# Gated recurrence: products and direction sums issued by GpSimd instead of VectorE

### Which function is being tuned?

```python
def rglru_coeffs(u, w_a, b_a, w_i, b_i, lam):
    ub = u.reshape(B, T, N_LRU_BLOCKS, LRU_BLOCK_W)
    r = jax.nn.sigmoid(jnp.einsum('btnk,nkj->btnj', ub, w_a).reshape(B, T, W) + b_a)
    i = jax.nn.sigmoid(jnp.einsum('btnk,nkj->btnj', ub, w_i).reshape(B, T, W) + b_i)
    log_a = -LRU_C * jax.nn.softplus(-lam) * r
    a = jnp.exp(log_a)
    bx = jnp.sqrt(-jnp.expm1(2 * log_a)) * (i * u)
    return a, bx

# for each direction d: scan h = a*h + bx over the context, then over x from its last state
y_x = (jax.nn.gelu(h_x @ w_gate) * (rec_x[0] + rec_x[1])) @ w_out
```

### What does the change do?

The products of input gate and u (`gated`) go from VectorE to GpSimd, ahead of the squares of the same pair: groups 0 and 1, then the sum of both directions and its product with the gelu gate for the pair before (`both_ways`), then groups 2 and 3. For the last pair the sum stays on VectorE. The low halves `Gl` of the first eight tiles are formed after the scans of pair 3, which is one product group earlier in VectorE's order than before. The three counts of `stay` go from 12, 4, 32 to 2, 0, 18.

```diff
@@ TensorE
                 if j > 1:
-                    stay((1, 0, 0)[j - 2], (12, 4, 32)[j - 2])
+                    stay((1, 0, 0)[j - 2], (2, 0, 18)[j - 2])
                 gates(j)
@@ VectorE
-            def gated(j):
-                for d, m in groups:
-                    g = 2 * d + m
-                    if (j, g) == (4, 3):
-                        E.wait_ge("g.hi", 2)
-                        tt(Gl[:, 0:8, :], L_g[:, 0:8, :], f32(Gh[:, 0:8, :]), ALU.subtract).then_inc(sems["g.lo"], 1)
-                    E.wait_ge("lw.read", 8 * j + 2 * g + 2)
-                    E.wait_ge("lr.read", 2 * j + m + 1)
-                    E.mark(tt(slots[3 * g + 2], slots[3 * g + 2], L_u[:, j % 2, m, :], ALU.mult), "iu")
...
-                    if d:
+                    if d and j == 4:
                         xx = slots[3 * m + 1][:, 0:256]
                         E.wait_ge("scan", E.n["scan"])
                         E.step(tt(xx, xx, O[:, 0:256], ALU.add))
                         E.wait_ge("lg.read", jt // 2 + 1)
                         own()
-                        E.mark(tt(L_g[:, jt, :], L_g[:, jt, :], xx, ALU.mult), "gg")
+                        tt(L_g[:, jt, :], L_g[:, jt, :], xx, ALU.mult).then_inc(sems["gg"], 1)
...
-            gated(0)
...
-                gated(j + 1)
+                if j == 3:
+                    E.wait_ge("g.hi", 2)
+                    tt(Gl[:, 0:8, :], L_g[:, 0:8, :], f32(Gh[:, 0:8, :]), ALU.subtract).then_inc(sems["g.lo"], 1)
@@ GpSimd
+            def gated(j, g):
+                E.wait_ge("lw.read", 8 * j + 2 * g + 2)
+                E.wait_ge("lr.read", 2 * j + g % 2 + 1)
+                e.tensor_tensor(slots[3 * g + 2], slots[3 * g + 2], L_u[:, j % 2, g % 2, :], ALU.mult).then_inc(sems["iu"], 1)
+
+            def both_ways(j, m):
+                jt, xx = 2 * j + m, slots[3 * m + 1][:, 0:256]
+                E.wait_ge("scan", 4 * j + 3 + m)
+                E.step(e.tensor_tensor(xx, xx, slots[3 * m + 7][:, 0:256], ALU.add))
+                E.wait_ge("lg.read", jt // 2 + 1)
+                E.wait_ge("pool.step", E.n["pool.step"])
+                e.tensor_tensor(L_g[:, jt, :], L_g[:, jt, :], xx, ALU.mult).then_inc(sems["gg"], 1)
+
             for j in range(5):
+                gated(j, 0)
+                gated(j, 1)
+                if j:
+                    both_ways(j - 1, 0)
+                    both_ways(j - 1, 1)
+                gated(j, 2)
+                gated(j, 3)
                 for g in range(4):
```

### What did one profiled run look like?

How to read it: one execution, slowest core, us unless ns; L and a number is a source line. 1 busy time by engine, 2 the same in 40 slices (tenths; PEclk the granted TensorE clock), 3 DMA queues, 4 the chain that set the end, 5 groups by cost and what they waited for, 6 DMA issues and landing times.

```text
span 2198.0 us, 35779 instructions
## 1 busy us (share of the span) xinstructions
PE 2106.0 (96%) x15061; PEld 1941.3 (88%) x15061; DVE 1691.6 (77%) x2325; ACT 991.7 (45%) x1332; POOL 82.2 (4%) x68
## 2 busy tenths in 40 slices
PE   7998899999999999899999899999999989999998
PEld 7998887999999998799998678878878887889998
DVE  5899867888888876788886774787876567987564
ACT  3443444534344444453345663432322258765443
POOL 0100100100000010010010000000000001110000
PEclk8999999999999999899999999999999999999999
DMA  7898843799979975267774102254565232134662
GB/s 268 294 328 299 291 151 104 229 315 329 299 259 327 324 226 175 91 216 252 241 246 160 38 1 70 78 180 154 172 223 198 75 118 70 49 104 152 218 195 77
DMA packets 343111, 417.46 MB, mean 190 GB/s; under 512 B 13754, under 2 KB 267688, under 8 KB 342952
## 3 DMA queue, kind: packets, MB, share of 16 engines
q1 hardware_dynamic: 339840, 411.86, 57.0%
q10 hardware_dynamic: 3112, 3.33, 0.5%
HBM read 414.09 MB, written 1.05 MB: 189 GB/s over the span
## 4 chain that ended last, share of the span: by engine, by line
PE 41%; DVE 10%; ACT 4%; issue 2%; POOL 0%; DVEq 0%; ACTq 0%; POOLq 0%
PE pb L657 40%; DVE ACC L2184 2%; ACT wh L1517 1%; DVE wl L2176 1%; PE pb L1345 1%; DVE T L2184 1%; DVE RS L2266 1%; DVE SM L2771 1%; DVE L_y L2184 1%; DVE L_y L2176 0%; DVE Hl L2184 0%; DVE L_y L2892 0%; DVE T L2176 0%; DVE L_u L2184 0%; ACT L_y L1518 0%
## 5 line engine op out<-in xcount | busy, mean ns | idle before, releaser
L657 PE MATMUL pb<-Hh,wh 128*128 128x256 f32 (+1 forms) x2624 | 792.4, 302 | 26.2 <-DVE wl L2176 16.6
L657 PE MATMUL pb<-Hl,wh 128*128 128x256 f32 (+1 forms) x2624 | 778.5, 297 | 0.0
L657 PE MATMUL pb<-Hh,wl 128*128 128x256 f32 (+1 forms) x2624 | 774.6, 297 | 0.0
L2176 DVE TENSOR_TENSOR wl<-raw,wh 128x2048 fp32r<-128x2048 f32 (+3 forms) x271 | 601.8, 2225 | 176.4 <-ACT wh L1517 175.9
L1517 ACT ACTIVATE wh<-raw 128x2048 fp32r<-128x2048 f32 (+3 forms) x271 | 502.5, 1856 | 378.6 <-PE pb L657 207.8
L657 PEld LDWEIGHTS pb<-Hh,wh 128*128 128x128 f32 x2624 | 504.3, 192 | 47.6 <-DVE wl L2176 19.4
L657 PEld LDWEIGHTS pb<-Hl,wh 128*128 128x128 f32 x2624 | 504.2, 192 | 14.9 <-issue 1.9
L657 PEld LDWEIGHTS pb<-Hh,wl 128*128 128x128 f32 x2624 | 502.0, 192 | 12.7
L657 PE MATMUL pb<-Bh,wh 128*128 128x256 f32 (+1 forms) x1376 | 417.6, 303 | 14.4 <-DVE XC L2184 6.3
L657 PE MATMUL pb<-Bl,wh 128*128 128x256 f32 (+1 forms) x1376 | 414.2, 301 | 0.0
L657 PE MATMUL pb<-Bh,wl 128*128 128x256 f32 (+1 forms) x1376 | 414.0, 301 | 0.0
(11 more groups left out here) (261 smaller groups left out, 2101.6 us busy)
## 6 DMA issues: line engine op xcount, KB each, us to landing
raw<-in_ffn_w_in_dram SPq DMA_DIRECT2D x88, 1024.0 KB, 7.4
raw<-in_ada_w_dram SPq DMA_DIRECT2D x320, 256.0 KB, 4.1
raw<-in_mlp_w_dram SPq DMA_DIRECT2D x64, 1024.0 KB, 5.4
raw<-in_ada_w_dram SPq DMA_DIRECT2D x80, 512.0 KB, 5.0
raw<-in_ffn_w_out_dram SPq DMA_DIRECT2D x32, 1024.0 KB, 7.7
raw<-in_mix_w_in_dram SPq DMA_DIRECT2D x22, 1024.0 KB, 5.8
raw<-in_ffn_w_out_dram SPq DMA_DIRECT2D x16, 768.0 KB, 6.3
raw<-in_attn_w_qkv_dram SPq DMA_DIRECT2D x12, 1024.0 KB, 6.7
```

The lines of the kernel that those rows point to most:

```text
L657: return e.matmul(o, l, r, start=st, stop=sp, skip_group_check=True)
L2176: return e.tensor_tensor(o, a, b, f)
```

### How fast was the old version?

| what | value |
|---|---|
| time, median of 3 runs | 2194.12 us |
| profiled execution's own span | 2198.0 us |
| TensorE busy | 2106.0 us (96%) |
| VectorE busy | 1691.6 us (77%) |
| ScalarE busy | 991.7 us (45%) |
| GpSimd busy | 82.2 us (4%), 68 instructions |
| granted TensorE clock | 0.8 in the first slice of 40, 0.9 or more in all others |
| stretch of the recurrence | about 1800 to 1969 us |

### What happened to the run time?

The edit hardly moved the run time (+0.46%).

| | before | after |
|---|---|---|
| time, median (4 runs each) | 2195.57 us | 2208.11 us |
| ratio, 95% interval | | 1.0046 (1.003 to 1.0063) |
| profiled execution's span | 2198.0 us | 2206.0 us |
| VectorE busy | 1691.6 us | 1683.4 us |
| GpSimd busy, instructions | 82.2 us, 68 | 133.1 us, 104 |

What follows compares the result with a forecast made beforehand. It took VectorE's queue, not TensorE, to limit the recurrence from the fourth pair on. A 5.5 us gain less 0.5 us for engines disturbing each other gave net 5 us: 2189.0 us, range 2185.0 to 2193.5.

Steps and rivals of the forecast that it cites:

- What bounds the recurrence: From the fourth pair on, VectorE's queue ends last, at 1928.4 us, not TensorE, which multiplies zeros for 14 us.
- What the relief brings: 20.5 us leave VectorE, little on the path: 1.8, 2.0, 1.2 us for second to fourth pair, 0.5 last; sum 5.5.
- the waits that the prediction named: Fourth pair's round: steps on the squares wait for GpSimd's squares (ending 1921.3, 1922.6 us), low halves for ScalarE.
- What the engines cost each other: GpSimd and VectorE disturb each other, mostly beside the scans, where VectorE has 1.7 us to lose; charged 0.5 us.
- the round that the prediction names: The fourth pair's round, in which VectorE stores the last low halves by 1928.4 us; gain counted there 1.2 us.
- The zeros: 28 fewer TensorE products of zeros, 0.44 us each, give nothing themselves; they keep the gate products' start from waiting.
- The side path: Idle time from missing zeros lowers TensorE's clock: one gate-product set 11 us longer, about 2200 us; slower, chance 0.08.

Runs made afterwards that it cites:

- the kernel with the added zeros: The change with old zeros (12, 4, 32), plus 6 before the fourth pair's recurrent input and 11 for 3 before the output projection: 4.8 us slower, ratio 1.0022.

### Why was the prediction wrong?

The measured outcome, 10.1 us slower, has two causes of like size, each shown alone. Work on GpSimd in VectorE's way: with the zeros as before and all new work on GpSimd, the kernel was 5.9 us slower (2.6 to 9.2), with what the clock lost behind the waits that this work made. Fewer zeros: cut alone, with nothing on GpSimd, they made it 4.4 us slower (1.5 to 7.3).

- What bounds the recurrence: right. The low halves that TensorE waits for are stored from VectorE's queue, behind the convolution and the steps on the squares.
- What the relief brings, forecast as 1.8, 2.0 and 1.2 us in the rounds of the second, third and fourth pair and 5.5 us in all: this step failed. The three rounds, each from the end of one pair's gate products to the next one's last low half, took 17.1, 16.4 and 13.0 us before, and 17.8, 16.4 and 13.0 with all the new work on GpSimd and the old zeros. In these traces nothing was gained: the scans beside the fourth pair's gate products now ended with them (1919.0 us), before 1.5 us ahead of them (1913.9 for 1915.4), and waits took the rest. The changed kernel itself shows 12.4 us in the last round, but fewer zeros alone, without any relief, show 12.6: late gate products shorten this measure. VectorE waited for ScalarE (2.3 us) and for a GpSimd square (1.0 us), the waits that the prediction named.
- What the engines cost each other: this step failed. It read 0.35 us for each collision (a step of 0.68 us that took 1.03 beside a square), held that the scans have 1.7 us to spare, and charged 0.5 us in all. The trace of the kernel before had the true price. In the round that the prediction names, the row of 3.60 us for three steps holds one of 0.68 us and two of 1.52 and 1.55, those beside a square (duration in ns, least, median and most):

```profile
L2184 DVE SCALAR_TENSOR_TENSOR L_y<-L_s,L_y x3: 678/1522/1549, 1923.0 to 1925.1; 128x512 f32<-128x512 f32 x3
```

  The 1.03 us stand in the chain of work one round earlier (start us, us), where they are not an instruction's length: the step from 1897.24 us took 1.52 us.

```profile
1897.24 1.03 DVE L_y L2184
1898.28 0.41 issue
```

  So a collision cost 0.85 us, and the new ones cost as much: where a GpSimd product starts ahead of a VectorE instruction with two inputs in SBUF, VectorE lost 1.04 us on a product and 0.90 on a scan. That is more than the 0.69 us that moving one product saves. Before, the products stood behind the scans; on GpSimd they run beside the scans of the pair before. The first pair's scans took 11.4 us in place of 9.8, the next two 11.4 and 10.7. What stands behind them in VectorE's queue comes later by that: after the first pair's scans TensorE idled 2.5 us for a weight split, in place of 1.4 and 1.1. That it is the collision and not a late result is shown by 20 GpSimd products that nobody reads: added to the kernel before, they made it 14.1 us slower (8.6 to 19.6), and the first pair's scans took 12.5 us. It is the products that hurt: alone on GpSimd they cost 7.7 us (5.3 to 10.1), the sums alone nothing that can be told (-5.3 to +3.1).
- The zeros: this step failed too. The prediction said that fewer of them give nothing by themselves, and gave slower 8 chances in 100, by a fall of the clock, at about 2200 us. The wait for the last gate products, 13.0 us by the prediction's own row, could shrink by 1.2 us by its own sum, while the zeros in it went from 14.0 us to 7.9. That leaves 3.9 us of idle time, which the sum should have held; 4.7 were measured, and 4.7 ahead of the set before. The clock read 0.50 at 1905 to 1910 us and 0.56 at 1930 to 1935, and two sets of gate products took 13.0 and 13.9 us in place of 11.1 and 11.2. Only the first cut, 2 zeros for 12, cost nothing: with fewer zeros alone it let the third pair's set start 1.6 us sooner. The side path had the right mechanism; the price of one such set at half clock was put at 11 us and was 1.9 and 2.6, since the clock came back within the set (0.98 at 1910 to 1915 us).

What stays open: one execution of each kernel differs by 4.2 us in the stretch and by 5.8 from the stretch's start to the end of the program, while the timed runs differ by 6.6 to 13.8. The falls of the clock in the unchanged parts move from one execution to the next (0.52 at 1225 to 1230 us in the trace before, where the one after reads 1.00; 0.50 at 2170 to 2173 us after, where the one before reads 1.00), and one trace can't say how much of the rest is theirs.

The Trainium skill, "SBUF — State Buffer", section "SBUF: two separate sides", says that GpSimd and VectorE share a pair of ports as an exclusive lock, held for a whole instruction, against VectorE instructions with two inputs in SBUF. The traces agree: the losses are close to a whole GpSimd instruction (0.90 to 1.04 us against 1.04 to 1.29), and the convolution steps, which read one input from PSUM, took 0.75 us with a square beside them (before, 1921.6 us) and kept their mean of 0.749 us in the kernel after. The Trainium skill, "GPSIMD Engine Reference", section "3.1 Elementwise — side-by-side cycle accounting", gives 1.96 times VectorE's time for a two-input operation; here a product without a collision took 1.29 us against 0.69, which is 1.9 times.

### What carries over to other kernels?

Before moving work to GpSimd, ask what VectorE does at the moment at which it will run: each instruction there may cost a two-input VectorE instruction beside it more than it saves, so it should fall where VectorE waits, reads PSUM or is off the path. The price of a collision can stand in the trace before the change: take the longest single duration of the instruction, not the mean of a merged row and not a link of the chain of work, which can be shorter than the instruction. Filler matmuls are sized by the wait that is left after the change, worked out from the same sum as the gain: cut by more, the engine idles and its next matmuls may start at half clock.

### What did the runs show of the hardware?

- A GpSimd multiplication of 128x512 that nobody needs stretched a 256-column step of VectorE from 0.42 to 1.37 us; two such multiplications stretched two steps in a row from 0.85 to 2.73 us.
- Both sides lose: a product on GpSimd took 1.29 us with VectorE idle (kernel after, at 1831.8 us) and 2.82 us beside a weight split of 2.29 us on VectorE (unused products, at 1859.8 us).
- Idle time of TensorE of 2.1 us ahead of the fourth pair's gate products was followed by a clock of 0.66 (1905 to 1910 us) in the kernel with the added zeros, and 2.1 us in the same place by a clock of 1.00 in the one with the old zeros.
- With a clock of 0.50 to 0.64 in the 5 us around their start, 48 matmuls took 1.9 to 2.8 us longer (13.0 to 14.0 us in place of 11.1 and 11.2), not twice as long.
